# Third transposed x load behind the fifth weight slice, and its squares, its roots and the diagonal blocks moved, in an eight-core encoder kernel

### Which function is being tuned?

```python
def hybrid_layer(x, norm_g, w_in, sink, dw_w, dw_b, ln_g, ln_b, w_out):
    h = rms_norm(x, norm_g)
    proj = h @ w_in                       # 1024 -> 2816 columns
    q, k, v, g_attn, u_conv, g_conv = jnp.split(proj, SPLITS, axis=-1)
    attn = windowed_gqa(q, k, v, sink)    # |t-s| <= 128, 8 heads, 2 kv heads
    conv = conformer_conv(u_conv, dw_w, dw_b, ln_g, ln_b)   # GLU, depthwise 31, LayerNorm, swish
    mix = jnp.concatenate([attn * jax.nn.silu(g_attn),
                           conv * jax.nn.silu(g_conv)], axis=-1)
    return x + mix @ w_out

def trunk(x, ...):                        # DEPTH = 1
    x = hybrid_layer(x, ...)
    return rms_norm(x, final_g)
# x_prompt (8, 4096, 1024) and x_sample (2, 16384, 1024), float32
```

### What was edited?

The load of the third unit of x (unit 2) waits until weight slice w4, the fifth, has landed. The squares of that unit (`sq`) move on ScalarE from before the keys of unit 1 to behind its GLU chunks, among the query chunks; its sums (`ss`) move on TensorE to behind the queries; its roots (`va` to `vd`) stand among the gate chunks on VectorE. GpSimd builds the diagonal blocks (`dg`) once the roots of unit 1 are made. Nothing is added to or taken from the computation.

```diff
 PE_FIRST = (
     "ss0@4 ss1 ss2 ss3",
     "rb@3 ss0@4 ss1 ss2 ss3 k@0 v@1 rb+1@6 gl0@2 gv0@5 gl1@7 gv1@0 gl2@1 gv2@2 gl3@5 gv3@3",
-    "k@7 v@0 gl0@1 gv0@2 gl1@5 gv1@3 ss0@4 ss1 gl2@7 gv2@0 ss2 ss3 gl3@1 gv3@2 q0@5 q1@3 q2@6 q3@7 "
-    "ga0@0 ga1@1 ga2@2 ga3@5 gc0@0 gc1@1 gc2@2 gc3@3")
+    "k@7 v@0 gl0@1 gv0@2 gl1@5 gv1@3 gl2@7 gv2@0 gl3@1 gv3@2 q0@5 q1@3 q2@6 q3@7 "
+    "ss0@4 ss1 ga0@0 ss2 ss3 ga1@1 ga2@2 ga3@5 gc0@0 gc1@1 gc2@2 gc3@3")
 ACT_FIRST = (
     "sq0 sq1 sq2 sq3",
     "sq0 sq1 sq2 sq3 ke ve gt0 gt1 gt2 gt3",
-    "sq0 sq1 ke ve et sink gt0 gt1 sq2 sq3 gt2 gt3 qe0 qe1 qe2 qe3 gat0 gat1 gat2 gat3 gct0 gct1 gct2 gct3")
+    "ke ve et sink gt0 gt1 gt2 gt3 sq0 sq1 qe0 qe1 qe2 qe3 sq2 sq3 gat0 gat1 gat2 gat3 gct0 gct1 gct2 gct3")
 DVE_FIRST = (
     "va vb vc vd",
     "xn0 xn1 xn2 xn3 va vb vc vd xs+1 xn0+1 xn1+1 xn2+1 xn3+1 gu0 gu1 gu2 gu3",
-    "et gu0 gu1 gu2 half gu3 va vb vc vd gad0 gad1 gad2 gad3 gcd0 gcd1 gcd2 gcd3")
+    "et gu0 gu1 gu2 half gu3 gad0 va vb gad1 vc vd gad2 gad3 gcd0 gcd1 gcd2 gcd3")
 POOL_FIRST = (
     "w0 w1 w2 w3 w4 w5 w6 w7 w8 w9 dg0 dg1 dg2 dg3 w10 w11 w12 w13",
...
                             released(h, ("rb", 0 if x == 2 else x - 1, ()))
+                        if x == 2:
+
+                            h.wait_ge(s_w[4], 16)
                         h.dma_start(out=x_of(x)[:, :, :].rearrange("p k c -> p (k c)"),
                                     in_=xT_d[x, :, :]).then_inc(s_xr if x == 1 else s_xt, 16)
...
                     if x == 0:
                         g.wait_ge(s_const["id32"], 16)
                         g.wait_ge(s_const["dww"], 16)
+
+                        g.wait_ge(s_newton, root_upto(-2))
                     g.tensor_tensor(out=DG[:, 4 * x:4 * x + 4, :, :].rearrange("p c m o -> p (c m) o"),
```

### What did one profiled run look like?

How to read it: one execution, slowest core, us unless ns; L and a number is a source line. 1 busy time by engine, 2 the same in 40 slices (tenths; PEclk the granted TensorE clock), 3 DMA queues, 4 the chain that set the end, 5 groups by cost and what they waited for, 6 DMA issues and landing times.

```text
span 1211.7 us, 28610 instructions; the slowest of 8 cores (1205.2 to 1212.2 us)
## 1 busy us (share of the span) xinstructions
PE 1131.5 (93%) x9407; PEld 551.7 (46%) x9548; DVE 856.1 (71%) x1610; ACT 688.8 (57%) x1029; POOL 276.5 (23%) x410
## 2 busy tenths in 40 slices
PE   2899999999999999999999999999999999999875
PEld 1544444444444444444444444444444445444432
DVE  4544867779586776958677695867769586776786
ACT  3436555756565575746557564654757465474662
POOL 4101221212222122222212222221322212132234
PEclk9999999999999999999999999999999999999997
DMA  9982325243343524244352424435243343513504
GB/s 213 205 149 89 92 105 144 106 142 81 149 107 125 144 105 141 73 151 108 130 144 105 145 77 147 101 132 145 105 136 79 140 109 130 154 36 121 162 2 173
DMA packets 61487, 148.60 MB, mean 123 GB/s; under 512 B 7456, under 2 KB 40480, under 8 KB 59168
## 3 DMA queue, kind: packets, MB, share of 16 engines
q1 hardware_dynamic: 58752, 138.75, 37.6%
q0 software_dynamic: 2016, 7.87, 4.0%
q10 hardware_dynamic: 576, 0.15, 0.1%
HBM read 85.66 MB, written 33.55 MB: 98 GB/s over the span
## 4 chain that ended last, share of the span: by engine, by line
PE 71%; DVE 9%; issue 8%; DMA 5%; ACT 4%; POOL 1%; DVEq 0%; ACTq 0%; POOLq 0%; SPq 0%
PE ps L431 15%; PE ps L442 15%; PE ps L576 15%; PE ps L543 7%; PE ps L493 7%; PE ps L512 4%; PE ps L523 3%; DMA sb_XT<-xT 3%; DMA sb_Wp<-w_in 2%; PE ps L484 2%; DVE sb_XTOK L955 1%; ACT sb_PT L680 1%; PE ps L532 1%; PE ps L449 1%; DVE sb_PT L847 1%
## 5 line engine op out<-in xcount | busy, mean ns | idle before, releaser
L431 PE MATMUL ps<-sb_XN,sb_Wp 128*128 128x512 bf16 x1117 | 264.2, 379 | 6.7 <-ACT sb_YY L712 3.6
L680 ACT ACTIVATE sb_PT<-ps 128x1024 bf16<-128x1024 f32 x188 | 191.5, 1022 | 70.2 <-PE ps L512 70.0
L442 PE MATMUL ps<-sb_XN,sb_Wp 128*128 128x512 bf16 (+1 forms) x1008 | 227.8, 373 | 3.3 <-issue 1.9
L431 PEld LDWEIGHTS ps<-sb_XN,sb_Wp 128*128 128x128 bf16 x1152 | 106.0, 98 | 134.7 <-issue 21.0
L1024 POOL TENSOR_TENSOR sb_MA<-sb_TO,sb_SGA 128x256 bf16<-128x256 f32 x128 | 92.1, 720 | 298.8 <-DVE sb_TO L861 294.7
L847 DVE TENSOR_TENSOR sb_PT<-sb_PT,sb_ET 128x1024 bf16<-128x1024 bf16 x192 | 141.4, 763 | 24.5 <-ACT sb_PT L680 24.4
L730 ACT ACTIVATE sb_TH<-sb_XTOK 128x1024 bf16<-128x1024 f32 x60 | 63.3, 1055 | 164.0 <-DVE sb_XTOK L955 130.0
L962 DVE SCALAR_TENSOR_TENSOR sb_XTOK<-sb_XTOK,sb_SS,sb_fgb 128x1024 f32<-128x1024 f32 x60 | 89.8, 1497 | 80.1 <-POOL sb_SS L1033 80.1
L442 PEld LDWEIGHTS ps<-sb_XN,sb_Wp 128*128 128x128 bf16 x1024 | 95.4, 98 | 110.9 <-issue 9.0
L576 PE MATMUL ps<-sb_Wo,sb_MTC 128*128 128x512 bf16 x498 | 128.9, 380 | 0.7
L576 PE MATMUL ps<-sb_Wo,sb_MTA 128*128 128x512 bf16 x480 | 125.6, 381 | 3.5 <-DVE sb_XT L955 0.9
(11 more groups left out here) (99 smaller groups left out, 1431.5 us busy)
## 6 DMA issues: line engine op xcount, KB each, us to landing
sb_R<-sb_HB SPq DMA_DIRECT2D x256, 135.0 KB, 3.3
sb_XT<-xT SPq DMA_DIRECT2D x15, 2048.0 KB, 9.1
sb_XTOK<-xtok SPq DMA_DIRECT2D x60, 512.0 KB, 3.4
y<-sb_XTOK SPq DMA_DIRECT2D x60, 512.0 KB, 2.7
sb_Wp<-w_in POOLq DMA_DIRECT2D x9, 512.0 KB, 28.2
sb_XT<-xT SPq DMA_DIRECT2D x4, 512.0 KB, 9.0
sb_R<-xT SPq DMA_DIRECT2D x1, 2048.0 KB, 17.0
sb_Wo<-w_out POOLq DMA_DIRECT2D x4, 512.0 KB, 24.9
```

The costliest lines, as they stand in the source:

```text
L431: m = t.matmul(P, lhsT=weight(kc, c0, 128), rhs=xn_of(stage[1], kc, x0, 512), start=(kc == 0), stop=(kc == KC - 1))
L442: m = t.matmul(out, lhsT=weight(kc, c0, 128), rhs=x, start=(kc == 0), stop=(kc == KC - 1))
L680: a.activation(out=PT[:, i % 2, kb, :, :], in_=PSA[:, b:b + 2, :], func=AF.Exp, scale=0.125, bias=kbias[:, kcol:kcol + 1] if edge else 0.0 ...
```

### What were the times without the change?

| what | value |
|---|---|
| median of 3 runs | 1219.58 us |
| lowest, highest run | 1214.46, 1386.16 us |
| profiled execution, device time | 1214.4 us |
| its span on the page | 1211.7 us (cores 1205.2 to 1212.2) |
| PE busy | 1131.5 us, 93% |
| DVE, ACT, POOL busy | 71%, 57%, 23% |
| chain that ended last | PE 71%, DVE 9%, issue 8%, DMA 5%, ACT 4% |
| granted TensorE clock | 0.991 to 0.992 on every core |

### Did it help?

The edit hardly moved the run time (-0.14%).

The changed kernel takes 1214.49 us (median of 22 runs) and the kernel before 1216.70 us (median of 22 runs). The ratio is 0.9986, with a 95% interval of 0.9980 to 0.9993: 1.7 us faster, clear of noise, and under a third of the 6 us of the sum. The medians differ by more, 2.2 us, because they are taken over all runs, while each ratio leaves out the runs in which the cores of one die ran slower at a lower clock.

A forecast was written before the change was run, and what follows sets the result against it. The prediction took weight slices to bound the first full unit's start: keys 6.5 us earlier, the earlier normalisation adding nothing of its own, a sum of about 6 us; likeliest 1213 us, range 1206 to 1219.

The forecast's parts named there:

- the sum: Whole kernel: the forecast gain of about 6 us, from an earlier start of the first full unit.
- The start is bound by the slices: Keys of unit 1 wait on weight slices; slice 4 near 39.7 us, keys at 41.9 us, 6.5 us earlier.
- The held load is in time: Third load of x overlaps slices 5 to 7, landing near 55 us, before its squares, then near 59, want it.
- The normalisation ends ahead of the slices: Unit 1's roots end 2.5 us earlier, its normalisation near 38.3 us instead of 40.5; nothing of its own added.
- the rival: Two bf16 copies behind unit 1's roots meet the diagonal blocks and wait; full one in four, 2 us one in six.
- a short block: At the two bf16 copies behind unit 1's roots: a wait of 2 us on the diagonal blocks; chance one in six.
- The full block: One bf16 copy waits out all 7.54 us of diagonal blocks; keys near 48.0, 1221 us with late x; one in four.
- a late x: Third load of x arriving late, counted with the full block in the 1221 us case; no separate size or chance given.
- The moved sums, roots and squares keep their lengths: Stages of the held x moved to later places: their durations were to stay unchanged; no size given.
- A shift there should reach the end nearly whole: From about 90 us TensorE is busy at 9 tenths, so an earlier first full unit shortens the total nearly equally.

### Why the range held and the sum was more than three times too large

The prediction gave a gain of about 6 us, 1213 us as the likeliest time and 1206 to 1219 as the range. The measured gain is 1.7 us. That the likeliest time came within 1.5 us of the measured 1214.49 is in part luck: it was counted down from 1219.58, the median of three runs of the kernel before, which is 1216.70 over 22. From there the same 6 us would have given 1210.7.

**The main cause.** The kernel is 1.7 us faster (ratio 0.9986, interval 0.9980 to 0.9993) because the load of the third unit of x no longer shares the DMA engines with the first weight slices. With that load alone put back the ratio was 1.0012, and the first full unit started 6.0 us later. The held load needs the late diagonal blocks beside it: with the blocks put back alone the ratio was 0.9995 (0.9986 to 1.0004). At the first full unit the change is 4.4 us ahead of the kernel before. Of these, 1.65 are gone at the start of the next unit, and the largest part of that goes because the same change pushes the x load and the output weights behind it (issued at 54 to 58 us instead of 42 to 47) against the shifted copies that the depthwise convolution needs. Where the rest goes is not settled (below). With the output weights moved behind those copies, and the diagonal blocks behind VectorE's two copies of unit 0's columns, both at once, the ratio was 0.9957 (0.9942 to 0.9972), 5.2 us; with the first of these alone it was 0.9986, with the second alone 0.9981.

**The start is bound by the slices: true of three cores in eight, and sized on one of them.** The prediction read slice times from the slowest core, core 5, and had the keys of unit 1 at 41.9 us, 6.5 us earlier. The slowest core after the change had them at 41.90, but that is another core, core 3, which had them at 44.82 before. The core that had been read, core 5, gained 5.1 us:

```profile
48.41 1.89 PE L431 MATMUL ps<-sb_XN,sb_Wp 128*128 128x512 bf16 x8
```

```profile
43.30 2.52 PE L434 MATMUL ps<-sb_XN,sb_Wp 128*128 128x512 bf16 x8
```

As the mean over the cores the keys moved from 46.8 to 42.3 us and the values from 48.5 to 44.1, 4.4 us. Before the change five of the eight cores showed no wait for slices 1 to 4 at all: they waited for the roots of unit 1, up to 6.0 us, and then ran all 64 GLU matmuls of unit 0 back to back; on core 0 those took 10.3 us, where four groups of 16 at the full clock (2.12 us each) make 8.5, with a granted clock of 0.50 from 36 to 40 us. The slices were close behind all the same: with the roots alone made 2.5 us earlier, every core waited for slices, and on the mean the start was 1.0 us later. After the change slice 4 was there at 36.4 to 40.2 us, 38.3 on the mean, earlier than the forecast 39.7, and the last GLU pair waited for VectorE instead. The mis-sized term is the start: 6.5 forecast, 4.4 measured.

**The held load is in time: right.** The forecast was that it lands near 55 us, before its squares want it: it landed at 56.2 us on the slowest core, and the squares started at 58.25.

**The normalisation ends ahead of the slices: wrong, the rival came true in its short form.** The prediction had the roots of unit 1 end 2.5 us earlier, which they did, and the normalisation of unit 1 behind them end before the last slice. It gave one chance in six to a short block on the two bf16 copies that stand between the two. It happened on every core: the second copy took 2.13 or 2.14 us instead of 0.42, and the last GLU pair waited 1.0 to 2.0 us for the normalisation behind it. The Trainium skill, "SBUF — State Buffer", section "SBUF: two separate sides", calls the port pair that VectorE and GpSimd share an exclusive lock, held for a whole instruction, where the later one fully blocks; on VectorE's side it names operations in a 2-port mode or with two SBUF inputs. If the bf16 copy is one of these, it must by that rule wait out the block that started ahead of it, and the trace agrees: 2.13 us beside a first block of about 2 us, and 0.42 us on every core with the blocks put behind the copies. The full block did not come; its forecast, 1221 us, also held about 2 us for a late x that no row had priced, and x was not late. Late blocks are still worth having: with them back in their old place, and the load held, the unit started 1.3 us later and the ratio was 0.9995.

**"The moved sums, roots and squares keep their lengths": 0.5 us off.** From the values of unit 1 to those of unit 2 the kernel before took 50.6 us on each core, the change 51.1 on those that had no other wait. Every kernel measured with the new order of stages has these 51.1 us on the cores without such a wait, and the kernel with the old order and late blocks has 50.6.

**"A shift there should reach the end nearly whole": this is the step that failed.** Of the 4.4 us at the start 2.75 reached the next unit and 1.7 the end. The prediction followed the squares of the held load and not the transfers that queue behind it. On the slowest core of both kernels the DMA engines are at 8 tenths or more from 2.5 to about 82 us, so what is taken out of the first 40 us is moved at the cost of what comes last, the shifted copies. Their issue went from 12.1 to 15.5 us on the mean, three cores then waited 1.4, 1.7 and 1.8 us for them, and two of these ran on at the lower clock, one of them losing 4.1 us in all between the two landmarks. Over eight cores that is 1.15 us. Starting the unit yet earlier made the wait worse: with only the blocks behind VectorE's copies all eight cores waited, 1.7 us on the mean, and unit 2 started 1.4 us later than with the change, though the ratio was 0.9981. With the output weights out of the way as well, no core waited and unit 2 started at 93.8 us instead of 96.3.

So of the 4.4 us won at the start, 0.5 went to the order of stages and 1.15 to the shifted copies, and 2.75 were left when unit 2's values began. In the profiled executions 1.2 are left at the end of the mean core.

**What stays open.** The other 1.5 us go between 99 us and the end. In all kernels TensorE waits 2.04 us for roots once between 128 and 138 us. In the profile of the change five of eight cores ran on at the lower clock for some microseconds behind that wait, in the profile of before none did, and in the six other kernels measured three to five did, four of them in the one that gained 5.2 us. Core 0 of the change, busy time by stages:

```profile
128.00:132.00 4.00, 1.96 (x16) 1.00 (x15) 3.36 (x9) 0.60 (x1) 0.00 (x0) 1.00 0.91 212
132.00:136.00 4.00, 3.95 (x13) 1.53 (x12) 3.17 (x7) 1.67 (x3) 0.67 (x1) 0.60 0.53 160
136.00:140.00 4.00, 4.00 (x30) 1.94 (x28) 3.16 (x7) 2.90 (x5) 1.83 (x2) 0.98 0.00 0
```

The execution profiled before may have been a lucky one: its mean core span is 1208.6 us, the mean over the compared runs of the same kernel 1209.6 and 1210.0 in the two sets of experiments. The kernel before with late blocks, whose loads stand as before, had three such cores. The start of unit 2 in one execution tells the time only roughly: the two edits on the change gained 5.2 us there and 5.2 by the ratio, the output weights behind the copies 3.6 and 1.7, and the blocks behind VectorE's copies 1.4 and 2.3. Whether the change makes the lower clock more likely there was not tested, and the held load was not run with the old order of stages. It is also not settled why the output weights behind the copies, alone, moved the waits away (unit 2 at 95.5 instead of 96.3 us) and left the ratio at 0.9986; its interval, 0.9976 to 0.9995, is wide enough to hold the 0.8 us.

### What carries over to other kernels?

When a load is held back so that others come first, list every transfer that waits for it or follows it, up to the first one that an engine needs: while the DMA engines are full, the gain ahead can be taken out of the last transfer in the line. Here something that nobody needed yet, the output weights, could be moved behind it; together with an earlier start that brought 5.2 us, and by itself nothing that the times show. Read a start-up from all cores, as the slowest core can be bound by another thing than the rest. And an earlier stage ahead of a late input is no gain by itself: here it only moved 5 us of idle time to just ahead of work that could no longer hide the lower clock.

### What did the hardware show beyond what was expected?

VectorE's wait for GpSimd was not one block long in each case, as a lock held for one instruction would give. When the copy started just behind the first of four back-to-back blocks of 1.95 us, it ended after that one (2.13 or 2.14 us in all). When a small operation started during the second or third, as in the kernel before, it ended only when the last of the four had: on the eight cores it took 2.81 to 5.05 us. The rows of core 7 in the kernel before:

```profile
24.23 7.55 POOL L994 TENSOR_TENSOR sb_DG<-sb_MTC 128x1024 bf16<-128x1024 f32 x4
...
26.83 5.05 DVE L903 TENSOR_SCALAR sb_NP<-sb_PV 128x128 int32<-128x128 int32 x1
```

It ends at 31.88 us, and the four blocks of that core end at 31.78.

A wait can cost more than its length on TensorE. Behind 1.36 us of waiting for the copies, core 3 of the change lost 2.4 us more on two depthwise chunks (3.60 and 2.65 us instead of 1.91), with a granted clock of 0.53; core 4 waited 1.75 us and lost nothing more (1.91). The Trainium skill, "TensorE: Matmul & The Clock Gate", section "What's actually happening", says that the array's clock is gated by how busy TensorE has lately been, between 1.2 and 2.4 GHz. The trace agrees in the levels, and in that the lower one follows idle time; the two cores show that the length of the last wait alone does not tell whether it comes.

Issuing is not free of the transfers either: SyncE took 10.3 to 12.7 us for the same sixteen copies in the kernel before and in the two kernels with the output weights behind them, and 13.4 to 17.3 us in the change and with the blocks behind VectorE's copies, where those weights were issued at 54 to 58 us, just ahead of the copies. With the blocks back in their old place and the load held it was 12.5 to 15.9 us.
